# A ninth expert-weight piece loaded ahead, inputs gathered for two experts at a time, and the embedding moved to experts 16 to 19

### Which function is being tuned?

```python
x = x + merged @ w_out
t = rmsnorm(x, g_moe)
logits = t @ w_router + b_router
vals, idx = top_k(logits, 4); wts = softmax(vals)
comb = einsum('tk,tke->te', wts, one_hot(idx, 32))
for e in range(32):                       # 12.6 MB of weights each
    gu = t @ w_gate_up[e] + b_gate_up[e]  # 1024 -> 2048
    gate, up = min(gu[:, :1024], 7), clip(gu[:, 1024:], -7, 7)
    h = (up + 1) * (gate * sigmoid(1.702 * gate))
    out += comb[:, e:e+1] * (h @ w_down[e] + b_down[e])
x = x + out
ple = rmsnorm(p @ w_ple, g_ple_post) * sigmoid(rmsnorm(x, g_ple) @ w_ple_gate)
y = rmsnorm(x + ple, g_final)
```

### What does the change do?

- The weight stream's ninth piece (expert 1, third gate/up piece) is loaded once, in two halves, into the bias scratch in `u_tok` and the place of the embedding weights; the pieces behind it each move one place on in the ring.
- The inputs of two experts are gathered at once, already transposed: the token rows are the stationary operand, the selection matrix of both experts (128 columns) the moving one. This takes 24 matmuls of 128 columns per pair, in banks 6 and 7, in place of two gathers (six matmuls of 512 columns each) and two sets of transposes.
- For the first pair, two token tiles are gathered ahead and scaled on ScalarE, and VectorE adds the third tile's part.
- State transposes, embedding and the state stores move from experts 0 to 3 to experts 16 to 19; the embedding's weights and inputs are loaded behind expert 1's gate/up.
- The copy of the residual moves behind expert 1's hidden copy; the transposed hidden rows are copied on ScalarE, not VectorE.

```diff
+LATE_QUAD = 4
+EXTRA = SLOTS
...
         def place(Q, i, q):
             at = PIECES * i + q
-            return at % SLOTS, Q * (QUAD_PIECES // SLOTS) + at // SLOTS
+            if isinstance(Q, int) and Q == 0 and at < SLOTS:
+                return at, 0
+            return (at - 1) % SLOTS, Q * (QUAD_PIECES // SLOTS) + (at - 1) // SLOTS
...
+            def extra_piece():
+                i, q = divmod(EXTRA, PIECES)
+                sp.wait_ge(bias_cast, BIAS_PARTS)
+                sp.wait_ge(merged_ready, KC)
+                src = w_gate_up[0, i, 2 * P * q:2 * P * q + 2 * P, :].rearrange("(p k) c -> p k c", k=2)
+                for k in range(2):
+                    sp.dma_start(extra_rows[k], src[:, k, :]).then_inc(extra_landed, 16)
...
             for at in range(SLOTS):
                 s = MOE_SLOT[at]
+                if at == 6:
+                    extra_piece()
...
-            pool.wait_ge(bias_cast, BIAS_PARTS)
+            chunk_filled(pool, "up", EXTRA // PIECES)
+            pool.dma_start(wple, w_ple[0].rearrange("(k p) c -> p k c", p=P)).then_inc(p_landed, 16)
+            pool.wait_ge(sel_w_ready, 1)
             for t in range(2):
                 pool.dma_start(p_tok[:, t, :], p_prompt[0, 0, P * t:P * t + P, :]).then_inc(p_landed, 16)
...
-                for g in range(2):
-                    mm = pe.matmul(ps[64 * g:64 * g + 64, b, :], sel[:, t, :], x_tok[:, t, 512 * g:512 * g + 512],
-                                   start=(t == TILES[0]), stop=(t == TILES[-1]))
+                return pe.matmul(ps[:, b, (c % 4) * P:(c % 4) * P + P], x_blocks[t][:, c // 2, c % 2, :], sel[t],
+                                 start=start, stop=stop)
...
+            def gather(m, late):
+                pe.wait_ge(sel_ready, m + 1)
+                for b in B_X:
+                    pe.wait_ge(emptied[b], inputs_gathered(b, m, late) - 1)
+                    for c in range(4):
+                        for t in TILES:
+                            mm = gather_block(b, 4 * B_X.index(b) + c, t, t == TILES[0], t == TILES[-1])
+                    mm.then_inc(filled[b], 1)
...
-            def quad(Q, begins):
+            def quad(Q, late, embeds=False):
...
-                    gather(n + 1)
-                    if begins and i == 0:
+                    if embeds and i == 0:
                         turn_tails()
-                    if begins and i == 1:
+                    if embeds and i == 1:
                         embed()
+                    if i % 2 == 1:
+                        gather(m + 1, late or embeds)
                     pe.wait_ge(hidden_ready, n + 1)
-                    turn_rows("hT", n, h_blocks)
-                    chunk_read(pe, "x", n + 1)
-                    turn_rows("xT", n + 1, x_blocks)
+                    turn_hidden(n)
...
-            quad(0, True)
+            quad(0, False)
...
-            with pe.Fori(1, QUADS) as Q:
+            with pe.Fori(1, LATE_QUAD) as Q:
                 quad(Q, False)
+            quad(LATE_QUAD, False, embeds=True)
+            with pe.Fori(LATE_QUAD + 1, QUADS) as Q:
+                quad(Q, True)
```

More of the change, by code:

```diff
@@ L68 @@
 MOE_SLOT = [6, 7, 2, 3, 4, 5, 0, 1]
-CHUNK_BANK = {"gate": 0, "hT": 0, "xT": 1, "up": 1, "x": 2, "out": 2}
+CHUNK_BANK = {"gate": 0, "hT": 0, "up": 1, "out": 2}
 B_S, B_Y = 3, [4, 5, 6, 7, 3]
+B_X = [6, 7]
 PAIRS = NE // 2
 QUADS = NE // 4
+LATE_QUAD = 4
+EXTRA = SLOTS
 TILES = [2, 0, 1]
@@ L158, in plan_psum @@
     take("rank", 5)
+    for part in range(2):
+        for h in range(2):
+            take(("xg", part, h), B_X[h])
     late = [("state", i, h) for i in (2, 0, 1) for h in range(2)] + [("pT", t) for t in range(TT)] \
         + [("ple", t, h) for t in range(TT) for h in range(2)]
+    late_uses = [0] * 8
     for i, name in enumerate(late):
-        take(name, 4 + i % 4)
-    return turns, uses
+        bank = 4 + i % 4
+        turns[name] = (bank, uses[bank] + 2 * LATE_QUAD * (2 if bank in B_X else 1) + late_uses[bank])
+        late_uses[bank] += 1
+    return turns, uses, late_uses
 def plan_tail():
@@ L174, in chunk_turn @@
 def chunk_turn(kind, n):
-    turn = {"gate": 0, "hT": 1, "xT": 0, "up": 1, "x": -1, "out": 2}[kind]
-    return CHUNK_BANK[kind], (max(0, 2 * n + turn) if isinstance(n, int) else n * 2 + turn)
+    return CHUNK_BANK[kind], (n if kind in ("up", "out") else n * 2 + (kind == "hT"))
 def last_product(w, j):
@@ L192, in hybrid_layer @@
     piece_turn = front_pieces()
-    turns, bank_uses = plan_psum()
+    turns, bank_uses, late_uses = plan_psum()
     ctx = ExitStack()
@@ L294, in hybrid_layer @@
         g_post = flat_w[:, 4 * W + D:4 * W + 2 * D]
-        sel = flat_w[:, 4 * W + 2 * D:4 * W + 2 * D + TT * CAP].rearrange("p (t s) -> p t s", s=CAP)
-        sg = flat_w[:, 1536:2048]
+        sel = [flat_w[:, at:at + 2 * CAP] for at in (4 * W + 2 * D, 4 * W + 2 * D + 2 * CAP, 2 * D)]
+        xT_last = ya[:, :, 0:P]
         rstd_row = mixed[:, 0, :]
@@ L381, in quarter @@
         def quarter(q):
-            rows = ring[:, MOE_SLOT[q // 2], :, :].rearrange("p a b -> p (a b)").rearrange("p (k c) -> p k c", k=4)
+            rows = ring[:, MOE_SLOT[q // 2 - 1], :, :].rearrange("p a b -> p (a b)").rearrange("p (k c) -> p k c", k=4)
             return rows[:, 2 * (q % 2):2 * (q % 2) + 2, :]
+        extra_rows = [flat_u[:, 0:2 * D], wple.rearrange("p k c -> p (k c)")]
         def whole_piece(q):
@@ L392, in place, with piece_rows @@
             at = PIECES * i + q
-            return at % SLOTS, Q * (QUAD_PIECES // SLOTS) + at // SLOTS
+            if isinstance(Q, int) and Q == 0 and at < SLOTS:
+                return at, 0
+            return (at - 1) % SLOTS, Q * (QUAD_PIECES // SLOTS) + (at - 1) // SLOTS
+        def piece_rows(Q, i, q):
+            if isinstance(Q, int) and Q == 0 and PIECES * i + q == EXTRA:
+                return extra_rows
+            rows = whole_piece(place(Q, i, q)[0])
+            return [rows[:, 2 * D * k:2 * D * k + 2 * D] for k in range(2)]
         def column_half(name):
@@ L430, in pair_bank, with sums_before, inputs_gathered @@
             return B_Y[2 * t + h] if t < TT - 1 else B_Y[-1]
-        def sums_before(bank, m):
-            return (m * 2 if bank == B_S else m) + (bank_uses[bank] - 1)
+        def sums_before(bank, m, late):
+            return (m * 2 if bank == B_S or bank in B_X else m) + (bank_uses[bank] - 1 + (late_uses[bank] if late else 0))
+        def inputs_gathered(bank, m, late):
+            if isinstance(m, int) and m == 0:
+                return bank_uses[bank]
+            return m * 2 + (bank_uses[bank] - 1 + (late_uses[bank] if late else 0))
         tail_turns = plan_tail()
@@ L559, in _ @@
                 expert_piece(at, at % PIECES, at // PIECES)
-            for at in range(SLOTS, QUAD_PIECES):
-                i, q = divmod(at - SLOTS, PIECES)
+            for at in range(EXTRA + 1, QUAD_PIECES):
+                i, q = divmod(at - SLOTS - (1 if at <= 2 * SLOTS else 0), PIECES)
                 piece_used(q, i)
-                expert_piece(at % SLOTS, at % PIECES, at // PIECES)
+                expert_piece((at - 1) % SLOTS, at % PIECES, at // PIECES)
             with sp.Fori(0, QUADS - 1) as quads:
@@ L859, in _, with gather_block @@
             router_logits(1)
-            def gather_tile(b, t):
-                for g in range(2):
-                    mm = pe.matmul(ps[64 * g:64 * g + 64, b, :], sel[:, t, :], x_tok[:, t, 512 * g:512 * g + 512],
-                                   start=(t == TILES[0]), stop=(t == TILES[-1]))
-                return mm
-            pe.wait_ge(sel_ahead, 1)
[L869 to L872, removed]
+            x_blocks = [x_tok[:, t, :].rearrange("p (j c k) -> p j k c", c=P, k=2) for t in range(TT)]
+            def gather_block(b, c, t, start, stop):
+                return pe.matmul(ps[:, b, (c % 4) * P:(c % 4) * P + P], x_blocks[t][:, c // 2, c % 2, :], sel[t],
+                                 start=start, stop=stop)
+            pe.wait_ge(sel_ahead, 1)
+            for h in range(2):
+                b = begin(("xg", 0, h))
+                for c in range(4 * h, 4 * h + 4):
+                    for t in TILES[:2]:
+                        mm = gather_block(b, c, t, t == TILES[0], t == TILES[1])
+                mm.then_inc(filled[b], 1)
             pe.wait_ge(member_ready, 3)
@@ L881, in _ @@
             pe.wait_ge(sel_ready, 1)
-            gather_tile(inputs_bank, 1).then_inc(filled[inputs_bank], 1)
+            for h in range(2):
+                b = begin(("xg", 1, h))
+                for c in range(4 * h, 4 * h + 4):
+                    mm = gather_block(b, c, TILES[-1], True, True)
+                mm.then_inc(filled[b], 1)
             def turn_state(i, src):
@@ L913, in half, with turn_hidden @@
                 return slice(g * CAP, g * CAP + CAP)
[L915 to L926, removed]
+            def gather(m, late):
[5 more added lines that the diff above has]
```

(89 more changed lines are left out.)

110 lines of the change are left out of this document (53 added, 57 removed).

### Where does the old version spend its time?

One profiled execution on the slowest core, in us unless ns is written; L12 is line 12 of the kernel. 1 busy time (PEld: TensorE's weight loads), 2 busy tenths in 40 slices (PEclk: granted clock), 3 DMA queues, 4 the chain that ended last, 5 costly groups with the idle time before them and its releaser, 6 DMA issues.

```text
span 1248.0 us, 13952 instructions
## 1 busy us (share of the span) xinstructions
PE 1203.2 (96%) x5423; PEld 522.5 (42%) x5423; DVE 354.5 (28%) x828; ACT 215.9 (17%) x414; POOL 28.3 (2%) x63
## 2 busy tenths in 40 slices
PE   8999999989999999999999999999999999999987
PEld 6777777433333333333333333333333333333332
DVE  4444114241133231322223231322222222232223
ACT  2555402112401100010001100010000000100124
POOL 1000100004000000000000000000000000000000
PEclk9999999999999999999999999999999999999999
DMA  9834664369899999999999999999999999999921
GB/s 304 286 132 154 202 271 144 110 235 399 370 428 428 427 427 427 429 429 429 429 429 429 429 429 429 429 429 429 429 429 429 429 429 429 429 429 429 426 115 38
DMA packets 51055, 446.85 MB, mean 358 GB/s; under 512 B 8086, under 2 KB 9206, under 8 KB 26344
## 3 DMA queue, kind: packets, MB, share of 16 engines
q1 hardware_dynamic: 48320, 440.30, 85.2%
q0 software_dynamic: 2592, 6.10, 1.6%
q10 hardware_dynamic: 112, 0.03, 0.0%
HBM read 444.90 MB, written 1.88 MB: 358 GB/s over the span
## 4 chain that ended last, share of the span: by engine, by line
PE 72%; DMA 22%; DVE 3%; POOL 1%; ACT 1%; issue 0%; SPq 0%; DVEq 0%; ACTq 0%
PE ps L954 23%; DMA ring<-in_w_gate_up 20%; PE ps L674 16%; PE ps L972 13%; PE ps L986 6%; PE ps L864 3%; PE ps L927 2%; PE ps L822 2%; PE ps L1063 2%; DMA out<-work 1%; PE ps L939 1%; POOL out L643 1%; PE ps L668 1%; PE ps L710 1%; PE ps L1070 1%
## 5 line engine op out<-in xcount | busy, mean ns | idle before, releaser
L954 PE MATMUL ps<-ring,work 128*64 128x512 f32 x2048 | 448.4, 593 | 18.4 <-DMA ring<-in_w_gate_up 18.4
L954 PEld LDWEIGHTS ps<-ring,work 128*64 128x64 f32 x2048 | 144.1, 137 | 304.4 <-issue 262.1
L972 PE MATMUL ps<-ring,work 128*64 128x512 f32 x1024 | 225.2, 592 | 0.0
L674 PE MATMUL ps<-work,ring 128*128 128x288 f32 x752 | 184.5, 407 | 0.0
L674 PEld LDWEIGHTS ps<-work,ring 128*128 128x128 f32 x752 | 142.5, 190 | 40.7 <-issue 1.7
L1733 DVE TENSOR_SCALAR work<-ps 128x512 f32<-128x512 f32 x32 | 22.1, 691 | 389.0 <-PE ps L954 389.0
L972 PEld LDWEIGHTS ps<-ring,work 128*64 128x64 f32 x1024 | 71.8, 137 | 130.6 <-issue 128.8
L1304 ACT ACTIVATE work<-work 128x512 f32<-128x512 f32 x32 | 20.1, 630 | 429.4 <-DVE work L1733 429.4
L864 PE MATMUL ps<-x_tok,work 128*64 128x512 f32 x396 | 91.6, 596 | 0.7 <-DVE work L1597 0.7
L1597 DVE TENSOR_SCALAR work<-iota_slot,slot,stat 128x64 f32<-128x64 f32 x99 | 25.1, 310 | 209.1 <-PE ps L972 209.1
L986 PE MATMUL ps<-work 128*128 128x512 f32 (+1 forms) x192 | 76.6, 615 | 2.1 <-ACT work L1318 2.1
(11 more groups left out here) (221 smaller groups left out, 603.7 us busy)
## 6 DMA issues: line engine op xcount, KB each, us to landing
ring<-in_w_gate_up SPq DMA_DIRECT2D x128, 2048.0 KB, 27.6
ring<-in_w_down SPq DMA_DIRECT2D x64, 2048.0 KB, 32.9
ring<-in_w_in SPq DMA_DIRECT2D x7, 2048.0 KB, 14.3
ring<-in_w_proj_b SPq DMA_DIRECT2D x2, 2048.0 KB, 7.8
ring<-in_w_proj_a SPq DMA_DIRECT2D x2, 2048.0 KB, 8.6
ring<-in_w_out SPq DMA_DIRECT2D x2, 2048.0 KB, 12.2
ring<-in_w_ple_gate SPq DMA_DIRECT2D x4, 1024.0 KB, 27.4
ring<-in_w_in SPq DMA_DIRECT2D x2, 1024.0 KB, 8.5
```

Of the source, the lines that this page charges most:

```text
L674: mm = pe.matmul(out(b), lhs, rhs, start=(k == 0), stop=(k == len(pairs) - 1))
L954: mm = pe.matmul(ps[half(g), b, :], xg[:, k, :], whole_piece(s)[:, at + 512 * g:at + 512 * g + 512], start=False, stop=(k == KC - 1))
L972: mm = pe.matmul(ps[half(g), b, :], hT[:, 4 * j + k, :], whole_piece(s)[:, at + 512 * g:at + 512 * g + 512], start=False, stop=(4 * j + k ...
```

### How fast was the old version?

| | before |
|---|---|
| median of 3 runs | 1250.73 us (1250.08 to 1252.73) |
| the profiled execution, its own time | 1249.74 us |
| its span | 1248.0 us |
| TensorE busy | 1203.2 us (96%) |
| VectorE, ScalarE busy | 354.5 us, 215.9 us |
| moved by DMA | 446.85 MB, mean 358 GB/s |
| TensorE waiting for gate/up weights | 18.4 us in 16 waits |
| chain that ended last, by engine | PE 72%, DMA 22% |

### Faster or slower?

Run time stayed within half a per cent, down by 0.3%.

| | before | after |
|---|---|---|
| median | 1250.4 us (1248.02 to 1252.73, 6 runs) | 1247.37 us (1246.14 to 1248.57, 6 runs) |
| ratio, with its 95% interval | 1 | 0.997 (0.9959 to 0.9981) |
| the profiled execution, its own time | 1249.74 us | 1246.14 us |
| its span | 1248.0 us | 1244.4 us |
| moved by DMA | 446.85 MB | 447.04 MB |

The kernel is faster by 0.3%: 3.8 us by the ratio, 3.6 us between the two spans.

A forecast was written before the change was run, and what follows sets the result against it. TensorE sets the pace to about 700 us, then the weight stream, full from 350 us, which sets when the last weights land; 4.9 + 4.4 - 3.0 + 1 = 7.3 us gained, so 1243.4 us, range 1239 to 1248.5.

The forecast's parts named there:

- A full stream from 350 us on, so a piece loaded ahead is worth 4.9 us: Gap during the output projection: moving the ninth piece there leaves one piece less behind, 4.9 us gained.
- Idle stream ahead of 350 us, 4.4 us back by the late embedding: Between 280 and 350 us: 4.9 us idle because transposes and embedding hold up experts 0 and 1; about 4.4 us back.
- The 13 us of extra TensorE work cost nothing in experts 16 and 17: Experts 16 to 19: moved transposes and embedding cost TensorE some 13 us, but there it waits for weights anyway.
- 3.0 us for 1.3 MB of embedding weights and inputs in the full stretch: Full stretch of the stream: embedding weights and inputs, 1.3 MB, now move there and cost 3.0 us.
- 24 matmuls of 0.2 us, so about 2.1 us less TensorE work in a pair: Each pair's gather: drops 6.9 us of gathers and transposes, adds 24 matmuls of 128 columns, 0.2 us each, 4.8 us.
- About 1 us gained behind the last piece: Behind the last weight piece: the gather for two experts gives about 1 us.
- The start of expert 0 within 1 us: Start of expert 0: claimed to stay within 1 us of the kernel before.
- The slower way that was named, 0.43 us a matmul: Pair gather: 24 matmuls take 0.43 us each, 10.3 us a pair; time about 1262 us; slower by over 0.2%: 0.06.

### Why was the prediction right in direction and its sum too large?

The forecast was 1243.4 us, 7.3 us faster; measured were 1247.37 against 1250.4 us, ratio 0.997 (0.9959 to 0.9981), 3.8 us faster. The time lies in the forecast range of 1239 to 1248.5 us.

The main cause of the gain is the ninth piece of expert weights, loaded while the stream had nothing to do. Without it, all else unchanged, the kernel takes 1253.24 us, ratio 1.0016: the piece is worth 5.8 us. Everything else together costs 2.0 us, where the forecast had 2.4 us of gain. Three runs split the change:

| kernel | ratio | step |
|---|---|---|
| before | 1 | |
| gather for two experts alone | 1.0097 | 12.1 us slower |
| and the embedding in experts 16 to 19 | 1.0016 | 10.1 us faster |
| and the ninth piece (the change) | 0.9970 | 5.8 us faster |

The two profiled executions, 3.6 us apart, can be added up along TensorE's timeline. "The projection" is its first product with the output projection, ahead of the experts; "the last sums" are the matmuls that add the last pair's results to the tokens.

| part | before | after | change | forecast |
|---|---|---|---|---|
| start to the projection | 218.3 us | 219.2 us | +0.9 us | 0, within 1 us |
| projection to the use of the last gate/up piece | 958.6 us | 953.1 us | -5.5 us | -6.3 us (-4.9 - 4.4 + 3.0) |
| from there to the end of the last down product | 15.0 us | 17.7 us | +2.7 us | -1 us |
| the last sums (clock 0.78 in the mean, then 1.00) | 6.4 us | 4.7 us | -1.7 us | 0 |

The stream's part came out nearly as forecast, within 0.8 us. What stands behind the last piece was forecast with the wrong sign. In the trace of the kernel without the ninth piece the same parts are +2.2, -1.2, +2.7 and 0.0 us against the kernel before. There is one trace of each kernel, and two whose programs are the same up to the last gather differed by 1.4 us in the second part, so single microseconds of it are not shown.

**A full stream from 350 us on, so a piece loaded ahead is worth 4.9 us: right.** It gave 5.8 us by the ratios, known to about 2 us, and 4.3 us in the second part of that sum.

**Idle stream ahead of 350 us, 4.4 us back by the late embedding: right in what happened there, but not what the move is worth.** The stretch from 280 to 350 us rose from 387 to 426 GB/s. But the forecast took the embedding's cost from the kernel before and the gather's from elsewhere, as if they added. They don't: with the gather for pairs and the embedding left in expert 1, TensorE waits 8.85 us for the state stores instead of 1.11 us, and the stream idles for half of 30 us. So the late embedding mostly pays back what the new gather costs behind an early one, 10.1 of 12.1 us. In that kernel the embedding stands ahead of the gather; before the change it stands behind it, and the new gather in that place was not tried.

**The 13 us of extra TensorE work cost nothing in experts 16 and 17: its cost in time was small, but not as told.** The transposes take 4.1 us, not 3.6 us, and the wait for the state stores wasn't in the forecast: the embedding is written over the rows that these stores read, so ScalarE copies its first result, and TensorE goes on, only when the last store has landed. Behind a full stream the last store lands 23.8 us after it was issued, and the embedding waits 9.4 us. TensorE's clock is granted at half, 1.2 GHz, from 775 to 785 us, and the stream drops to 382 GB/s between 780 and 800 us: 46 GB/s over 20 us, 0.9 MB. Windows of the changed kernel (stretch, us, busy time of each engine, granted clock, DMA share, GB/s):

```profile
765.00:770.00 5.00, 3.11 (x8) 1.09 (x6) 0.00 (x0) 0.00 (x0) 0.00 (x0) 1.00 1.02 430
770.00:775.00 5.00, 0.00 (x0) 0.00 (x0) 0.00 (x0) 0.00 (x0) 0.00 (x0) 0.71 1.01 428
775.00:780.00 5.00, 2.48 (x6) 0.65 (x8) 0.00 (x0) 2.05 (x4) 0.00 (x0) 0.50 1.02 433
780.00:785.00 5.00, 3.68 (x16) 2.57 (x13) 0.00 (x0) 1.15 (x2) 0.56 (x1) 0.50 1.00 426
785.00:790.00 5.00, 5.00 (x41) 5.00 (x41) 0.84 (x2) 0.00 (x0) 0.00 (x0) 0.93 1.00 422
790.00:795.00 5.00, 4.99 (x28) 1.96 (x28) 0.55 (x1) 0.97 (x2) 0.00 (x0) 1.00 0.85 361
```

The clock falls after TensorE has stopped at 768 us. The stream is hit only from 790 us, when the issued pieces run out; the next one is issued at 794.82 us. Yet in a run that transposes and stores the states in expert 0 again all this is gone, and the ratio is 0.997 as well; with the last gather cut short besides, it is 0.9951 against 0.9958. So the hole of 0.9 MB, 2.1 us at 428 GB/s, cost 0.0 us by one pair of kernels and 0.9 us by the other, each known to about 2 us.

The Trainium skill states in "DMA: Bandwidth & Descriptors", section "Why a DMA increments its semaphore by 16 and not by 1", that a DMA runs on up to 16 engines which finish independently, and that only the full count means that all has landed. This case's traces agree as far as they go: at the end of the stream, from 1190 to 1192 us, the mean share is 0.14 with the states early and 0.45 in the changed kernel, but the last gate/up piece is used within 0.2 us in both. Whether one slow DMA engine held that piece back was not tested; the profile doesn't show a share by engine.

**3.0 us for 1.3 MB of embedding weights and inputs in the full stretch: not confirmed.** No run took these loads out. Taking 1.04 MB of gain vectors out of the later stretch showed no change (0.9969 against 0.9970, each with an interval of about 0.001 to either side), where the same rule, bytes over 428 GB/s, asks for 2.4 us. In the sum above the three terms of the stream together are short by 0.8 us only.

**24 matmuls of 0.2 us, so about 2.1 us less TensorE work in a pair: mis-sized.** The 24 take 5.9 us, 0.24 us each. And without the second set of transposes nothing covers the copy of the hidden rows, 0.34 us in every even expert. A pair went from 55.88 to 55.48 us, 0.4 us less.

**About 1 us gained behind the last piece: the step that failed with the wrong sign.** For a pair, the gather became cheaper; behind the last gate/up piece stands one gather for experts that don't exist, and that went from 2.75 to 5.92 us. The way from the use of that piece to the end of the last down product grew from 15.0 to 17.7 us. With that gather cut to two matmuls the kernel took 1246.21 us, ratio 0.9958, 1.5 us less, which is within the intervals' overlap; in its trace the down product starts 2.9 us earlier behind the piece, and takes 1.7 us longer at half clock. Against the 1 us of the forecast this is some 3.7 us, the largest single miss of the sum, in one trace of each kernel. Up to 0.9 us of the growth may be slack that the kernel before had: it doesn't wait for its last gate/up piece, and at 4.9 us a piece from its last wait, at 1146.56 us, that piece landed near 1176.0 us by estimate, 0.9 us ahead of its use. In the profiled execution 1.7 us came back by the clock alone: the last sums ran at the full clock, 4.68 against 6.37 us before.

**The start of expert 0 within 1 us: about right.** TensorE begins it at 268.49 against 267.39 us, 1.1 us later, and the front had already begun 0.9 us later (its main products from 19.79 against 18.90 us). In the traces of the six experiments it begins at 268.30 to 269.99 us, always 49.3 us behind the projection, where the kernel before has 49.1 us. So the change itself adds 0.2 us, and the rest comes from the front; whether the change makes the front later, or the one trace of the kernel before is an early one, is open.

**The slower way that was named, 0.43 us a matmul, did not occur.**

What stays open: how the 2.0 us by which all but the ninth piece slow the kernel split by the measured times, and whether the late embedding and the ninth piece would do as well or better with the old gather. That kernel wasn't tried.

### What carries over to other kernels?

- Where a stream from memory is full to the end, look for the gap ahead of it: a piece loaded there was worth its whole time (5.8 us for 2.1 MB). A hole in the middle showed less than its bytes: closing one of about 1 MB was worth 0.0 us in one pair of kernels and 0.9 us in another, and taking 1.04 MB of other traffic out 0.1 us, where bytes over 428 GB/s give over 2 us. About 1 us isn't ruled out.
- Two moves that share a wait don't add. The pair gather cost 12.1 us behind an embedding that waits for stores and 2.0 us with the embedding moved away; price each part with the others in place.
- When work is made larger and rarer, look at its last instance: it can stand behind the last transfer, where its whole length counts and not its mean.

### What did the runs show of the hardware that was not expected?

- Small stores beside a full stream are slow to land. The last of 27 stores of 4 to 60 KB landed 18.2 us after its issue in the kernel before, and 23.2 to 23.8 us where the stream was full at that time. The Trainium skill says in "DMA: Bandwidth & Descriptors", section "Queues, rings and completion order", that each DMA engine goes round between the queues that have work for it; the traces agree in so far as the stores land late but need not wait for all that the weight queue holds (its pieces take 28 to 35 us from issue to landing there).
- Pauses of TensorE of about 2 us came with a half clock right behind them in some executions and not in others. Of the last sums, all behind a wait of 2.1 us, those before the change took 6.37 us at a granted clock of 0.78 in the mean from 1192 to 1196 us, those after 4.68 us at 1.00; with the states early again it was 6.36 us. That is 1.7 us of span between two traces, and nothing shows that the change brings it.
